# A hybrid decoder block on eight cores: first weight chunk in one load, small tables and bias rows on ScalarE's DMA queue, squares folded as they arrive

### Which function is being tuned?

```python
h = rmsnorm(x, g_mix)                                   # the sum of squares of x sets the scale r1
pu, pv, q, k, v, gate_a, gate_b = split(h @ w_in)       # widths 512, 512, 512, 128, 128, 1024, 1024
y_a = gelu(pu) * (tril(w_s) @ rmsnorm(gelu(pv), g_sgu) + b_s)      # within chunks of 128 positions
# attention: window 128, blocks [previous, current], a T5 relative-position bias, a sink per head
scores = q @ k.T * scale + rel_bias[buckets]            # masked outside the band
y_b = softmax_with_sink(scores) @ v
merged = sigmoid(gate_a) * (y_a @ w_pa) + sigmoid(gate_b) * (y_b @ w_pb)
x = x + merged @ w_out
up = causal_depthwise_conv(rmsnorm(x, g_ffn) @ w_up, w_conv) + b_conv
gate, val = split(up)
x = x + (silu(gate) * val) @ w_down
out = rmsnorm(x, g_final)
```

### What was edited?

SyncE's queue now carries only x, the weight chunks (chunk 0 as one 1 MB load behind the first part of x), g_final and the output. The parameters, the bias table, the bucket rows, g_sgu, b_s, w_s, the store of the bias rows and the reads of the band go to ScalarE's queue, in ScalarE's program. The store stands behind the two `h_hi` copies, the band's reads between the second and the third `hi`, behind a wait for the store. VectorE's single reduction of the squares becomes three additions of 128 x 516 as the parts arrive and one of 128 x 258. `lo(0)` moves ahead of the first read-out of q.

```diff
--- before.py
+++ after.py
@@ -233,7 +233,6 @@
         s_raw = [sem(f"raw_loaded{i}") for i in range(RAW)]
         s_hi = sem("unit_hi_made")
         s_lo = sem("unit_lo_made")
-        s_raw_k = [sem("k_weights_loaded0"), sem("k_weights_loaded1")]
         s_unit = sem("unit_multiplied")
         s_par = sem("params_loaded")
         s_x = [sem(f"x_loaded{i}") for i in range(XPARTS)]
@@ -252,6 +251,7 @@
         s_hlo = sem("h_lo_made")
         s_sq = sem("x_squared")
         s_ssq = sem("x_squares_added")
+        s_fold = sem("x_squares_folded")
         s_sum = sem("x_squares_summed")
         s_ms = sem("mean_square_ready")
         s_rc = sem("rsqrt1_ready")
@@ -375,30 +375,8 @@
                 ks = slice(i * XK, (i + 1) * XK)
                 sp.dma_start(xt[:, ks, :], x[:, ks, :]).then_inc(s_x[i], 16)
                 if i == 0:
-                    sp.dma_start(par[:, :], params).then_inc(s_par, 16)
-                if i % 2 == 0:
-                    cols = slice(i * XK * P, (i + 2) * XK * P)
-                    sp.dma_start(raw[:, 0, U_K, cols], weights[0][:, U_K, cols]).then_inc(s_raw_k[i // 2], 16)
-            sp.dma_start(rb[0:NBUCKET, :], rel_bias).then_inc(s_rb, 16)
-            sp.dma_start(brow[0:NBUCKET + 1, :], bucket_rows).then_inc(s_rb, 16)
-            sp.dma_start(raw[:, 0, U_V, :], weights[0][:, U_V, :]).then_inc(s_raw[0], 16)
-            for c in range(1, 5):
-                load(c)
-            sp.dma_start(gs_bc[:, :], bcast(g_sgu, [AW])).then_inc(s_gmlp, 16)
-            sp.dma_start(bs_bc[:, :, :], bcast(b_s, [KA, TOK])).then_inc(s_gmlp, 16)
-            sp.dma_start(wsT[:, :, :], w_s).then_inc(s_gmlp, 16)
-
-            sp.wait_ge(s_rrow, 1)
-            sp.dma_start(scratch.rearrange("i h c -> h i c"),
-                         rrow[0:NH, :].rearrange("h (o c) -> h o c", o=1).to_broadcast([NH, QUARTER, RC + 1])
-                         ).then_inc(s_bout, 16)
-            load(5)
-            sp.wait_ge(s_bout, 16)
-            for p0 in range(0, P, QUARTER):
-                sp.dma_start(band[p0:p0 + QUARTER, :, :], band_src(p0)).then_inc(s_band, 16)
-            for h in range(G):
-                sp.dma_start(band_h[h * HALO:(h + 1) * HALO, :, :], halo_src(h)).then_inc(s_band, 16)
-            for c in range(6, U_F // 2 + 4):
+                    load(0)
+            for c in range(1, U_F // 2 + 4):
                 load(c)
             sp.wait_ge(s_mg, KD // 2)
             sp.dma_start(gfin[:, :], bcast(g_final, [D])).then_inc(s_gfin, 16)
@@ -448,17 +426,33 @@
                     act.activation(w_hi[:, i % RING, :], raw_of(SPLIT[i]), ACT.Copy).then_inc(s_hi, 1)
 
 
+            act.dma_start(par[:, :], params).then_inc(s_par, 16)
+            act.dma_start(rb[0:NBUCKET, :], rel_bias).then_inc(s_rb, 16)
+            act.dma_start(brow[0:NBUCKET + 1, :], bucket_rows).then_inc(s_rb, 16)
             for i in range(XPARTS):
                 ks = slice(i * XK, (i + 1) * XK)
                 act.wait_ge(s_x[i], 16)
                 act.activation(sq[:, ks, :], xt[:, ks, :], ACT.Square).then_inc(s_sq, 1)
+            act.dma_start(gs_bc[:, :], bcast(g_sgu, [AW])).then_inc(s_gmlp, 16)
+            act.dma_start(bs_bc[:, :, :], bcast(b_s, [KA, TOK])).then_inc(s_gmlp, 16)
+            act.dma_start(wsT[:, :, :], w_s).then_inc(s_gmlp, 16)
             for half in range(2):
                 ks = slice(half * KD // 2, (half + 1) * KD // 2)
                 act.wait_ge(s_h, (half + 1) * KD // 2)
                 act.activation(h_hi[:, ks, :], h[:, ks, PREV:EXT], ACT.Copy).then_inc(s_hhi, 1)
+            act.wait_ge(s_rrow, 1)
+            act.dma_start(scratch.rearrange("i h c -> h i c"),
+                          rrow[0:NH, :].rearrange("h (o c) -> h o c", o=1).to_broadcast([NH, QUARTER, RC + 1])
+                          ).then_inc(s_bout, 16)
             act.wait_ge(s_rt, 1)
             act.activation(r1[:, :], aux[:, R1, 0:EXT], ACT.Copy).then_inc(s_r1, 1)
-            hi(0, KA)
+            hi(0, 2)
+            act.wait_ge(s_bout, 16)
+            for p0 in range(0, P, QUARTER):
+                act.dma_start(band[p0:p0 + QUARTER, :, :], band_src(p0)).then_inc(s_band, 16)
+            for head in range(G):
+                act.dma_start(band_h[head * HALO:(head + 1) * HALO, :, :], halo_src(head)).then_inc(s_band, 16)
+            hi(2, KA)
 
             act.wait_ge(s_vT, 1)
             act.activation(v_sb[:, :, :], aux[:, VT, 0:2 * P].rearrange("p (b n) -> p b n", b=2), ACT.Copy)
@@ -585,13 +579,19 @@
             dve.memset(ms2[:, 1:2], 1.0)
             dve.wait_ge(s_par, 16)
             dve.tensor_scalar(nsink[:, :], par[:, C_SINK:C_SINK + NS], -1.0, None, ALU.mult)
-            for k in range(KD):
-                if k % XK == 0:
-                    dve.wait_ge(s_x[k // XK], 16)
-                dve.tensor_scalar(h[:, k, :], xt[:, k, :], par[:, C_GMIX + k:C_GMIX + k + 1], None,
-                                  ALU.mult).then_inc(s_h, 1)
-            dve.wait_ge(s_sq, XPARTS)
-            dve.tensor_reduce(ssq1[:, :], sq[:, :, :].rearrange("p k n -> p n k"), AX_X, ALU.add).then_inc(s_ssq, 1)
+            for i in range(XPARTS):
+                dve.wait_ge(s_x[i], 16)
+                for k in range(i * XK, (i + 1) * XK):
+                    dve.tensor_scalar(h[:, k, :], xt[:, k, :], par[:, C_GMIX + k:C_GMIX + k + 1], None,
+                                      ALU.mult).then_inc(s_h, 1)
+                if i:
+                    dve.wait_ge(s_sq, i + 1)
+                    if i > 1:
+                        dve.wait_ge(s_fold, i - 1)
+                    dve.tensor_tensor(sq[:, 0:XK, :], sq[:, 0:XK, :], sq[:, i * XK:(i + 1) * XK, :],
+                                      ALU.add).then_inc(s_fold, 1)
+            dve.wait_ge(s_fold, XPARTS - 1)
+            dve.tensor_tensor(ssq1[:, :], sq[:, 0, :], sq[:, 1, :], ALU.add).then_inc(s_ssq, 1)
             dve.wait_ge(s_bm, 1)
             dve.tensor_copy(rrow[0:NH, 0:RC], aux[0:NH, BIAS, 0:RC])
             dve.memset(rrow[0:NH, RC:RC + 1], 0.0).then_inc(s_rrow, 1)
@@ -623,8 +623,9 @@
                 dve.tensor_copy(q_halo[:, 2 * j * HALO:2 * (j + 1) * HALO].rearrange("p (h t) -> p h t", h=2),
                                 q_sb[:, 2 * j:2 * j + 2, 0:HALO]).then_inc(s_qh, 1)
 
+            lo(0, 1)
             q_out(0)
-            lo(0, 2)
+            lo(1, 2)
             q_out(1)
             lo(2, KA)
 
@@ -865,8 +866,6 @@
 
 
                 for k in range(kn):
-                    if u == U_K and k % (KD // 2) == 0:
-                        pe.wait_ge(s_raw_k[k // (KD // 2)], 16)
                     if ready is not None and k % step == 0:
                         pe.wait_ge(ready, k // step + 1)
                     mm = pe.matmul(dst, w_tile(u, at0 + k), acts[:, k, cols], start=k == 0, stop=k == kn - 1)
@@ -887,6 +886,7 @@
             for _ in range(WARMUP):
                 pe.matmul(aux[:, VT, 0:P], ones[:, :], ones[:, :], start=True, stop=True)
 
+            landed(pe, U_K)
             tile(U_K, ps[:, slot("k"), 0:EXT], h, slice(0, EXT), ready=s_h).then_inc(s_unit, 1)
 
             pe.wait_ge(s_rb, 32)
```

### What did one profiled run look like?

One profiled execution on the slowest core, in us unless ns is written; L12 is line 12 of the kernel. 1 busy time (PEld: TensorE's weight loads), 2 busy tenths in 40 slices (PEclk: granted clock), 3 DMA queues, 4 the chain that ended last, 5 costly groups with the idle time before them and its releaser, 6 DMA issues.

```text
span 240.5 us, 4212 instructions; the slowest of 8 cores (233.0 to 240.5 us)
## 1 busy us (share of the span) xinstructions
PE 224.9 (93%) x1687; PEld 208.0 (86%) x1687; DVE 113.6 (47%) x296; ACT 83.0 (35%) x177; POOL 4.4 (2%) x14
## 2 busy tenths in 40 slices
PE   6679799949999999999999999999999999999990
PEld 6449787749978999999999999999999999999980
DVE  1292450086541002322431748276374763995962
ACT  3230431503812311000100934436074371783643
POOL 1001010010000000000001000000000000000000
PEclk9799999988999999999999999999999999999999
DMA  5989656999999998899899588998898988950002
GB/s 99 214 219 323 262 214 167 246 402 323 319 322 349 338 320 308 311 281 299 250 322 379 180 292 285 343 302 335 255 346 338 322 330 253 405 218 4 0 0 87
DMA packets 11423, 63.49 MB, mean 264 GB/s; under 512 B 1243, under 2 KB 2700, under 8 KB 4364
## 3 DMA queue, kind: packets, MB, share of 16 engines
q1 hardware_dynamic: 11404, 63.23, 79.8%
HBM read 62.30 MB, written 0.92 MB: 263 GB/s over the span
## 4 chain that ended last, share of the span: by engine, by line
issue 46%; PE 31%; DMA 16%; SPq 2%; DVE 2%; POOL 0%; ACT 0%; POOLq 0%
PE ps L872 28%; DMA band_rows<-rrow 9%; DMA raw<-in_weights 4%; DMA xt<-in_x 3%; DVE ssq L594 2%; PE aux L957 1%; PE aux L949 1%; SPq L398 1%; SPq L400 1%; PE ps L970 1%; SPq L376 1%; SPq L381 0%; DVE outbuf L834 0%; POOL r_col L428 0%; ACT sq L454 0%
## 5 line engine op out<-in xcount | busy, mean ns | idle before, releaser
L872 PE MATMUL ps<-h,raw 128*128 128x130 f32 (+1 forms) x1120 | 136.4, 282 | 7.8 <-DMA raw<-in_weights 7.8
L872 PEld LDWEIGHTS ps<-h,raw 128*128 128x128 f32 x1120 | 132.1, 193 | 11.9 <-DMA raw<-in_weights 5.3
L448 ACT ACTIVATE w_hi<-raw 128x1024 fp32r<-128x1024 f32 x26 | 27.1, 1051 | 41.0 <-DMA raw<-in_weights 36.2
L581 DVE TENSOR_TENSOR w_lo<-raw,w_hi 128x1024 fp32r<-128x1024 f32 x26 | 31.5, 1219 | 2.6 <-ACT w_hi L448 2.6
L791 DVE SCALAR_TENSOR_TENSOR conv<-ups,par,conv 128x128 f32<-128x128 f32 x88 | 24.9, 344 | 0.0
L805 DVE TENSOR_TENSOR conv<-conv 128x128 f32<-128x128 f32 x22 | 6.3, 287 | 33.7 <-ACT conv L545 33.6
L539 ACT ACTIVATE conv<-ups,par 128x128 f32<-128x128 f32 x44 | 19.2, 483 | 2.9 <-DVE ups L779 2.9
L852 PE MATMUL aux<-w_hi,f_lo 128*128 128x512 f32 x44 | 18.2, 413 | 0.0
L854 PE MATMUL aux<-w_hi,f_hi 128*128 128x512 f32 x44 | 17.4, 395 | 0.0
L853 PE MATMUL aux<-w_lo,f_hi 128*128 128x512 f32 x44 | 17.3, 394 | 0.0
L872 PE MATMUL ps<-mrg,raw 128*128 128x130 f32 x128 | 14.5, 274 | 0.0
(11 more groups left out here) (132 smaller groups left out, 165.5 us busy)
## 6 DMA issues: line engine op xcount, KB each, us to landing
raw<-in_weights SPq DMA_DIRECT2D x55, 1024.0 KB, 8.0
xt<-in_x SPq DMA_DIRECT2D x4, 258.0 KB, 7.2
band<-band_rows SPq DMA_DIRECT2D x4, 256.0 KB
raw<-in_weights SPq DMA_DIRECT2D x2, 256.0 KB, 6.9
raw<-in_weights SPq DMA_DIRECT2D x1, 512.0 KB, 7.5
gfin<-in_g_final SPq DMA_DIRECT2D x1, 512.0 KB, 9.3
out_dram<-outbuf SPq DMA_DIRECT2D x2, 256.0 KB, 2.2
band_rows<-rrow SPq DMA_DIRECT2D x1, 384.0 KB
```

Of the source, the lines that this page charges most:

```text
L448: act.activation(w_hi[:, i % RING, :], raw_of(SPLIT[i]), ACT.Copy).then_inc(s_hi, 1)
L581: dve.tensor_tensor(w_lo[:, i % RING, :], raw_of(SPLIT[i]), w_hi[:, i % RING, :].bitcast(F32), ALU.subtract).then_inc(s_lo, 1)
L872: mm = pe.matmul(dst, w_tile(u, at0 + k), acts[:, k, cols], start=k == 0, stop=k == kn - 1)
```

### How long did it take before?

| | before |
|---|---|
| time, median of 3 runs | 263.08 us (262.39 to 263.25) |
| the profiled execution | span 240.5 us on core 3, the slowest of 8 (233.0 to 240.5 us); its time as a whole is not recorded apart from the three above |
| PE busy | 224.9 us (93%) |
| DVE, ACT busy | 113.6 us (47%), 83.0 us (35%) |
| PE busy 0 to 51 us, 51 to 235 us (core 3) | 41.02 us, 183.84 us |
| PE busy 0 to 51 us, cores 0 to 7 | 44.80, 43.88, 46.78, 41.02, 46.58, 43.98, 46.10, 45.29 us |
| mean granted TensorE clock | 0.985 on core 3 |
| DMA over the span | 63.49 MB, 264 GB/s |

### What was expected?

TensorE was taken as the bound, busy almost without a gap behind the first 51 us, so early gains stay. 263.1 - 3.4 (wait for chunk 6) - 0.5 (pv's start) = 259.2 us, between 255.5 and 265.0.

### Did it help?

Run time went up by 7.0%.

| | before | after |
|---|---|---|
| time, median | 263.16 us (262.39 to 264.36) | 281.43 us (280.83 to 281.75) |
| ratio | 1 | 1.0704 (95% interval 1.0668 to 1.0740) |
| both run again, side by side | 240.06 to 241.81 us | 259.35 us (258.06 to 260.58), ratio 1.0758 (1.0651 to 1.0864) |

The change costs about 18 us. Each program's times stand on two levels some 20 us apart, by the clock that TensorE was granted in that execution (before 263 and 241, after 281 and 259); the last row sets the faster level of both side by side (three of seven executions of before, all four of after), and on both levels the ratio is 1.07 to 1.08.

The account below looks back on a forecast made before the run.

Parts of the forecast that it names:

- what happens in the first stages stays: Behind the first 51 us TensorE is busy almost without a gap (183.84 of 184 us), so early gains stay.
- The wait for chunk 6 goes: TensorE's last early wait for weights, 3.4 us, is removed, as SyncE issues chunks 5 to 7 some 25 us earlier.
- V starts about 1 us earlier: In the first stages, V's weights arrive with K, x3 lands about 2 us later; V starts about 1 us earlier.
- pv 0.5 us earlier: At the start of pv, once chunk 3 has landed (27.35) and is split: 0.5 us of gain.
- the way to the other side: ScalarE waits for a 22 us store before its third hi; third pv unit at about 43, about 266 us; slower: 0.24.

### Why was the prediction wrong?

**Main cause.** The kernel is 18 us slower (281.43 against 263.16, and 259.35 against 241 run again) because the store of the attention bias rows (384 KB, written to DRAM) and the reads of the band (the same rows read back skewed) moved to ScalarE's queue and into ScalarE's program. The store there took 28 to 30 us, ScalarE stood at the wait for it ahead of its third high part, and TensorE was idle for 16.6 us in one trace and 19.4 us in the other in the middle of the projection pv. With the store and the reads alone put back on SyncE, and all the rest of the change kept, the kernel took 239.26 us, 1.4% less than before (ratio 0.9856, 0.9747 to 0.9966).

**The sum of it.** In two traces with the late stages at a granted clock of 1.00 the span went from 241.0 to 257.6 us. TensorE's waits went from 11.2 us (10.1 for weights, 1.1 at the start) to 25.3 us (19.4 for the low part of pv's third unit, 4.9 for chunk 0, 1.0 at the start), which is 14.1 us more; its busy time went from 224.3 to 226.7 us, 2.4 more. The matmuls right behind the wait ran at half the clock (0.50 from 54 to 60 us), which by their spacing is worth about 2.3 us, an estimate. Waits and busy time together are 16.5 of the 16.6 us.

**Right: what happens in the first stages stays.** The prediction said that TensorE never waits for a chunk behind 51 us, so that what is gained early stays. The same held for the loss: from 100 to 235 us TensorE was busy without a gap in the changed kernel as well, and the loss of the first 60 us came out at the end.

**The wait for chunk 6 goes: right, but hidden.** It was put at 3.4 us, because SyncE would issue the chunks behind the store much earlier. It did: chunk 6 was issued by 9.6 instead of 42.1, and no wait for a chunk behind chunk 0 is left in the changed kernel. But TensorE came to chunk 6 so late there, behind its stall, that this doesn't show what the early issue was worth. With the store back on SyncE the wait is gone too, as chunk 6 was then issued at 37.9 instead of 42.6. And the early issue was counted as a gain only: these are the chunks that the store met on the DMA engines.

**Wrong in sign: V starts about 1 us earlier, and pv 0.5 us earlier.** The forecast looked only at the last part of x, behind 0.5 MB more; but TensorE's K needs chunk 0 and each part of x in turn. V started at 18.57 instead of 15.88, 2.7 us later. TensorE's K waited for a whole 1 MB (first matmul at 8.89 instead of 7.78), the second part of x landed behind it at 11.7 instead of 9.2, and K ended at 17.7 instead of 13.4. The 0.5 us, the second term of the sum, did not come either: pv's first matmul was at 31.16 and 30.07 in the two traces of the change, at 29.93 and 28.56 in those of before. Together this was a cost, but no large one: with the store and the reads alone put back on SyncE, V started at 19.82 and pv 3.9 us later (32.41 against 28.56), and the waits for chunks 5 and 6 that fell away behind it (1.65 and 3.43 us) gave that back, and the span was 238.0 against 241.0 us.

**The step that failed: the store was left out of the sum.** The sum holds only the two gains, 3.4 and 0.5 us; the store and ScalarE's wait for it stand in it at nothing. They appear only as the way to the other side, with a chance of 0.24 for slower: 22 us again, from 15 to 37, the third unit ready at 43, about 266 us, which already lay above the top of the range, 265.0. That was the mechanism, chain and all; every size in it was too small. The store was issued at 18.2 and 19.3, since K ended later and TensorE makes the rows behind K; the store took 28.3 and 29.9 us; the reads' issues took 4.3 to 4.8 us; the third unit was ready at 54.3 and 55.3. In place of a term of nothing the runs showed a wait of 16.6 and 19.4 us on TensorE. The 22 us came from a queue in which nothing but chunk 5 stood behind the store, as SyncE itself waited for it. Once the store was on another queue, SyncE didn't wait: it had issued twelve chunks by 31.7 us, and the DMA engines were 99% busy from 37 to 54 us, at 322 GB/s.

**Why the store was slow.** That SyncE's chunks held it up is shown. It shares the 16 DMA engines with SyncE's chunks. With SyncE held at chunk 5 until the store had landed it took 15.95 us and came 4.2 us behind the last table ahead of it; without that, 13 us behind that table. The band's reads fit that: with SyncE held first and then released, the last of them took 32.1 us, beside seven chunks issued within 4.1 us. The Trainium skill, "DMA: Bandwidth & Descriptors", section "Queues, rings and completion order", states that the queues of SyncE and ScalarE are rings on the same 16 engines, each of which goes round between the rings that have work. The traces agree as to the shared engines: a second queue gave 384 KB no way around the chunks; how the turns are shared between the two queues they don't show. The three tables (772 KB) ahead of the store on its own queue may hold the other part, about 15 us: w_s landed at 34.5 and the store was issued at 19.3. That part is argued from these two times and not shown. How long the store would take at the head of its queue wasn't tried.

**Where the cost would not go away.** A late store has two prices here: ScalarE's program stands still until it lands, and the band, which VectorE needs ahead of the spatial matmuls, comes late. With ScalarE's wait and the reads moved behind all four high parts the wait of 16.6 us vanished and the kernel took 267.9 us, ratio 1.1045: TensorE waited 7.5 us for the gelu of pv and 15.7 us for the spatial matmuls, since the band landed at 73.4. With SyncE held until the store had landed it took 264.82 us, ratio 1.0909: TensorE waited 5.7 us at pv and 14.0 us for the spatial matmuls. With TensorE kept busy by matmuls of ones in most of the wait it took 259.94 us, no less than the change's 259.35. Lessening one price left the other, or raised it.

**Not the clock.** The first trace of the change showed TensorE at 0.81 to 0.91 from 100 us on, where it was never idle, and the first trace of before at 1.00. The same changed program run again had 1.00 there and took 259.35 us, with 1.0758 as the ratio to before (1.0704 the first time). So the clock of the late stages explains 281 against 259 us, and the 18 us stand without it.

### What carries over to other kernels?

A duration from issue to landing holds for the queue and the neighbours that it was read with. Before moving a transfer that something waits for to a second queue, ask what the first queue will do once it no longer waits: here it filled the engines with weights far ahead of need, and the small urgent transfer took 28 to 30 us, longer than the 22 us behind four chunks and the tables in one queue.

A DMA wait in the program of an engine that also computes is a wait of all that follows in that program. A wait for a store of 22 us cost two late chunks on SyncE (1.65 and 3.43 us of TensorE's time), and a wait for one of 28 to 30 us cost 17 to 19 us on ScalarE. And a late transfer with two users has to be made earlier, since making one user patient leaves the other.

### What did the runs show of the hardware beyond that?

- **Transfers slow each other also when nobody needs the other one yet.** The same 384 KB store took 14.3 us (on SyncE's queue, the tables on the other), 15.95 us (on ScalarE's, SyncE held), 22.1 and 22.6 us (on SyncE's, chunks and tables ahead of it) and 28 to 30 us (on ScalarE's, SyncE free). A stall of pv even helps the reads: in the changed kernel the eight buffers were full during the wait and SyncE issued nothing from 31.7 to 55.5 us, and the band's last read landed 8.2 and 12.2 us behind its issue in the two traces (14.1 us with the wait filled), against 22.2 us with the reads moved back and 32.1 us with SyncE held and released.
- **TensorE's granted clock differs from one execution to the next.** In one trace of the changed kernel it was 0.81 in a stretch in which TensorE was always busy:

```profile
180.00:235.00 55.00, 55.00 (x363) 52.64 (x363) 29.71 (x80) 22.30 (x50) 0.00 (x0) 0.81 0.78 276
```

  It was 1.00 in the same stretch of the same program in another. The Trainium skill, "TensorE: Matmul & The Clock Gate", section "Seeing it yourself", states a peak-current limiter that takes a whole die to 13/16 (0.81) of the clock once three of its cores run dense matmuls, and advises to count on it for all-core kernels. The 0.81 agrees; as a rule for this kernel it doesn't hold, as the later traces of it and of its variants ran that stretch at 0.97 to 1.00 on all cores, and in an execution of the kernel before two cores of a die were at 0.87 and 0.88 beside two at 0.98 and 0.99. So a profile and a time taken apart can differ by 20 us, and only runs side by side compare.
- **Half clock behind an idle stretch, and what it cost.** Behind 19.4 us of idleness TensorE's clock was 0.50 (its lower level, 1.2 GHz) from 54 to 60 us, and pv's matmuls stood 0.43 us apart instead of 0.23. With the stretch filled up to 3.8 us of idleness it was 0.72 from 54 to 60 us, seven matmuls were slowed, and the kernel took no less time.
